# Attention without a barrier before it: query units in the output projection's run-out, memory keys first

### What does this kernel compute?

```python
def memory_attend(h, mem_k, mem_v, w_mq, w_mo):
    q = (h @ w_mq).reshape(bsz, seq, MEM_HEADS, MEM_HD)
    s = jnp.einsum('blhd,bmhd->bhlm', q, mem_k) * (MEM_HD ** -0.5)
    pr = jax.nn.softmax(s, axis=-1)
    o = jnp.einsum('bhlm,bmhd->blhd', pr, mem_v)
    return o.reshape(bsz, seq, MEM_HEADS * MEM_HD) @ w_mo

def decoder_layer(...):
    y, ... = parallel_mixer(rms_norm(x, norm_mix), ...)      # ends with concatenate([c, d]) @ w_out
    x = x + y
    x = x + memory_attend(rms_norm(x, norm_mem_q), mem_k, mem_v, w_mq, w_mo)
    x = x + swiglu(rms_norm(x, norm_ffn), w_gate, w_up, w_down)
```

### What was edited?

Barrier 3, between the output projection and attention, is gone, and the later ones are numbered anew. Query units 0 to 5 are made in the three run-out steps of the output projection, units 6 and 7 after them; the units use other PSUM banks. SyncE asks for the memory keys first, when the last tile's matmuls are done, and for the samples' keys after the last transposes; GpSimd asks for the memory values and half of w_mo at the first of these points. The samples' scores in the attention loop come later: that of sample s in step s + 1, where those of samples 0 and 1 were made before the loop and that of sample s in step s - 2. The samples' gate factors (dve_ds0) are made by VectorE ahead of the barrier in front of the delta stage, and its memsets move one part-step later.

```diff
--- before.py
+++ after.py
@@ -1791,6 +1791,10 @@
         act.e.activation(out=rS[:], in_=rS[:], func=AF.Exp, scale=-0.5).then_inc(*up("act_ds", "rr"))
 
     def dve_ds0(dve):
+        dve.wait_ge(*on("act_g", "sb"))
+        dve.wait_ge(*on("act_g", "eg"))
+        dve.wait_ge(*on("act_g", "eGl"))
+        dve.wait_ge(*on("pe_g", "GT"))
         for a in range(2):
             ins = dve.e.tensor_tensor(out=gbM[:, a, :, :], in0=gbS[:, a, :].unsqueeze(1).to_broadcast([4, 4, NS]),
                                       in1=cst[0:4, C_OH16:C_OH16 + 4].unsqueeze(2).to_broadcast([4, 4, NS]),
@@ -1880,13 +1884,12 @@
                 dve_prep(dve, a, x)
             if ok(a - 2) and x == 3:
                 dve_chain(dve, a - 2, x)
-            if (a, x) == (0, 1):
+            if (a, x) == (0, 2):
                 dve.e.memset(Sst[:], 0.0).then_inc(*up("dve_d", "S0"))
                 dve.e.memset(Sb[:], 0.0).then_inc(*up("dve_d", "Sb0"))
                 for i in range(2):
                     ins = dve.e.memset(TTm[i][:], 0.0)
                 ins.then_inc(*up("dve_d", "TT0"))
-                dve_ds0(dve)
             if (a, x) == (NT + 1, 1):
                 dve_ds1(dve)
         dve_ds2(dve)
@@ -2029,6 +2032,9 @@
                 pe_sq(pe)
             if step == SQ + 1:
                 pe_qtok(pe)
+            if step > NT:
+                for u in range((step - NT - 1) * 2, (step - NT) * 2):
+                    pe_q_unit(pe, u)
 
     def act_out(act):
         for step in range(OS):
@@ -2049,6 +2055,9 @@
                 act_sq(act)
             if step == SQ + 2:
                 act_qtok(act)
+            if step > NT:
+                for u in range((step - NT - 1) * 2, (step - NT) * 2):
+                    act_q_unit(act, u)
 
     def dve_out(dve):
         for step in range(OS):
@@ -2076,21 +2085,27 @@
 
 
     def sp_b(sp):
-        for s in range(2):
+        sp.wait_ge(*on("pe_o", "mm", NT, 1))
+        sp.e.dma_start(out=kmT[:], in_=km_d.rearrange("c p m -> p c m")).then_inc(*up16("kmd"))
+        sp.wait_ge(*on("dve_o", "x1", NT))
+        sp.wait_ge(*on("pe_n", "tp", J2 + NT))
+        for s in range(NS):
             sp_key(sp, s)
-        sp.e.dma_start(out=kmT[:], in_=km_d.rearrange("c p m -> p c m")).then_inc(*up16("kmd"))
-        for s in range(2, NS):
-            sp_key(sp, s)
 
     def pool_b(pool):
+        pool.wait_ge(*on("pe_o", "mm", NT, 1))
         pool.e.dma_start(out=vmem[:], in_=mv_p.rearrange("(m p) c -> p m c", p=128)).then_inc(*up16("vmd"))
         load3(pool, wmo[0][:, :, :], w_mo, 0, 512, "wmo", 0)
 
     def qbank(u):
-        return 5 + u % 3 if u < 8 else 7
+        return (6, 7, 5)[u % 3] if u < 8 else 7
 
     def pe_q_unit(pe, u):
         c, t0 = u % 8, (u // 8) * 512
+        if u == 0:
+            normed(pe, J2 + 4)
+        elif u == 2:
+            pe.wait_ge(*on("dve_o", "x1", NT))
         if u >= 9:
             pe.wait_ge(*on("act_mq", "qa", u - 1))
         elif u >= 3:
@@ -2100,6 +2115,8 @@
 
     def act_q_unit(act, u):
         c, t0 = u % 8, (u // 8) * 512
+        if u == 0:
+            act.wait_ge(*on("pe_o", "mm", NT, 1))
         act.wait_ge(*on("pe_mq", "qa", u))
         act.e.activation(out=qa[:, c, t0:t0 + 512], in_=ps[qbank(u)][:, :], func=AF.Copy,
                          scale=1.0 / 16).then_inc(*up("act_mq", "qa", u))
@@ -2199,8 +2216,9 @@
                          func=AF.Copy).then_inc(*up("act_at", "o", t))
 
     def pe_attn(pe):
-        for u in range(8):
+        for u in range(6, 8):
             pe_q_unit(pe, u)
+        normed(pe, J2 + NT)
         pe.wait_ge(*on("kmd"))
         for step in range(NT + 3):
             if step < NT:
@@ -2215,8 +2233,12 @@
                 pe_q_unit(pe, q_unit_at(step, 1))
 
     def act_attn(act):
-        for u in range(8):
+        for u in range(6, 8):
             act_q_unit(act, u)
+        act.wait_ge(*on("dve_n", "xn", J2 + NT))
+        act.wait_ge(*on("pe_n", "tp", J2 + NT))
+        act.wait_ge(*on("qtd"))
+        act.wait_ge(*on("vnd"))
         for step in range(NT + 3):
             if 0 <= step - 1 < NT:
                 act_at1(act, step - 1)
@@ -2230,15 +2252,14 @@
                 act_q_unit(act, q_unit_at(step, 1))
 
     def dve_attn(dve):
-        dve_score(dve, 0)
-        dve_score(dve, 1)
+        dve.wait_ge(*on("pe_n", "tp", J2 + NT))
         for step in range(NT + 3):
             if step < NT:
                 dve_at0(dve, step)
             if 0 <= step - 1 < NT:
                 dve_at1(dve, step - 1)
-            if step + 2 < NS:
-                dve_score(dve, step + 2)
+            if 0 <= step - 1 < NS:
+                dve_score(dve, step - 1)
 
 
     def sp_key(sp, s):
@@ -2631,11 +2652,10 @@
         pe_delta(pe)
         barrier(pe, 2)
         pe_out(pe)
+        pe_attn(pe)
         barrier(pe, 3)
-        pe_attn(pe)
+        pe_mo(pe)
         barrier(pe, 4)
-        pe_mo(pe)
-        barrier(pe, 5)
         pe_ffn(pe)
 
     def act_program(e):
@@ -2648,11 +2668,10 @@
         act_delta(act)
         barrier(act, 2)
         act_out(act)
+        act_attn(act)
         barrier(act, 3)
-        act_attn(act)
+        act_mo(act)
         barrier(act, 4)
-        act_mo(act)
-        barrier(act, 5)
         act_ffn(act)
 
     def dve_program(e):
@@ -2662,15 +2681,15 @@
         dve_gates(dve)
         dve_qkv(dve)
         dve_kdec(dve)
+        dve_ds0(dve)
         barrier(dve, 1)
         dve_delta(dve)
         barrier(dve, 2)
         dve_out(dve)
+        dve_attn(dve)
         barrier(dve, 3)
-        dve_attn(dve)
+        dve_mo(dve)
         barrier(dve, 4)
-        dve_mo(dve)
-        barrier(dve, 5)
         dve_ffn(dve)
 
     def pool_program(e):
@@ -2687,12 +2706,11 @@
         pool_delta(pool)
         barrier(pool, 2)
         pool_out(pool)
-        barrier(pool, 3)
         pool_b(pool)
         pool_wmo(pool)
+        barrier(pool, 3)
+        pool_probs(pool)
         barrier(pool, 4)
-        pool_probs(pool)
-        barrier(pool, 5)
         pool_ffn(pool)
 
     def stored(sp):
@@ -2713,11 +2731,10 @@
         stored(sp)
         barrier(sp, 2)
         sp_out(sp)
+        sp_b(sp)
         barrier(sp, 3)
-        sp_b(sp)
+        sp_values(sp)
         barrier(sp, 4)
-        sp_values(sp)
-        barrier(sp, 5)
         sp_ffn(sp)
         stored(sp)
```

### What does the profiler show before the change?

The page is one execution under the profiler, slowest core; times in us unless marked ns, Lnnn a source line. Parts: engine busy times, 40 slices in busy tenths (PEclk is TensorE's granted clock), DMA queues, the critical chain, the costliest instruction groups (busy, mean ns, idle before and its releaser), DMA issues.

```text
span 1425.6 us, 26594 instructions; the slowest of 8 cores (1413.7 to 1425.6 us)
## 1 busy us (share of the span) xinstructions
PE 1227.7 (86%) x9590; PEld 677.9 (48%) x9590; DVE 671.1 (47%) x1671; ACT 515.3 (36%) x1059; POOL 166.9 (12%) x170
## 2 busy tenths in 40 slices
PE   1878728999878888979869869979999999999997
PEld 1333314454446676844425544435555445555443
DVE  3334544545535675546639855632322222333355
ACT  4445444333435666533427753321111001111222
POOL 1000011100026665310000000000100000000000
PEclk9999858999978887569879989989999999999999
DMA  9864405200155254537197839646845000962022
GB/s 227 156 141 94 105 26 96 31 1 11 27 84 118 80 102 111 92 90 187 54 231 195 233 93 246 192 76 113 127 77 92 12 1 24 146 121 45 15 118 106
DMA packets 120414, 145.98 MB, mean 102 GB/s; under 512 B 14606, under 2 KB 94750, under 8 KB 120255
## 3 DMA queue, kind: packets, MB, share of 16 engines
q1 hardware_dynamic: 69263, 109.67, 27.7%
q0 software_dynamic: 51024, 34.62, 18.2%
HBM read 160.87 MB, written 19.17 MB: 126 GB/s over the span
## 4 chain that ended last, share of the span: by engine, by line
PE 73%; DMA 8%; DVE 8%; issue 5%; ACT 4%; SPq 1%; DVEq 0%; POOL 0%; ACTq 0%; POOLq 0%
PE ps L403 39%; PE ps L2481 11%; PE ps L404 5%; DMA wsl_m<-w_in 3%; PE ps L1107 3%; DMA kmT_h<-km_d 2%; PE ps L834 2%; PE ps L1722 1%; PE ps L1431 1%; PE ps L466 1%; PE ps L1441 1%; DMA u_d<-upad_bu 1%; PE ps L2332 1%; DVE Kt_at L2264 1%; DMA qb_qb<-q_d 1%
## 5 line engine op out<-in xcount | busy, mean ns | idle before, releaser
L403 PE MATMUL ps<-hT_m,wsl_m 128*128 128x512 bf16 (+1 forms) x840 | 177.7, 351 | 9.9 <-DMA wsl_m<-w_in 6.4
L2463 ACT ACTIVATE sgf_f<-ps 128x416 f32<-128x416 f32 (+1 forms) x110 | 56.6, 514 | 330.4 <-PE ps L404 330.4
L2472 DVE TENSOR_TENSOR aT_f<-ps,sgf_f 128x416 bf16<-128x416 f32 (+1 forms) x110 | 64.7, 588 | 217.6 <-PE ps L404 217.6
L2481 PE MATMUL ps<-wdn_f,aT_f 128*128 128x512 bf16 (+1 forms) x748 | 162.2, 379 | 3.6 <-DVE aT_f L2472 2.1
L403 PE MATMUL ps<-hT_m,wg_f 128*128 128x416 bf16 (+1 forms) x770 | 153.5, 340 | 0.7 <-ACTq L412 0.7
L403 PE MATMUL ps<-hT_m,wu_f 128*128 128x416 bf16 (+1 forms) x770 | 153.5, 340 | 0.0
L2481 PEld LDWEIGHTS ps<-wdn_f,aT_f 128*128 128x128 bf16 (+1 forms) x748 | 71.6, 97 | 93.9 <-issue 9.0
L403 PEld LDWEIGHTS ps<-hT_m,wsl_m 128*128 128x128 bf16 x840 | 72.2, 101 | 86.3 <-issue 24.0
L403 PEld LDWEIGHTS ps<-hT_m,wg_f 128*128 128x128 bf16 x770 | 75.4, 98 | 60.7 <-issue 2.4
L403 PEld LDWEIGHTS ps<-hT_m,wu_f 128*128 128x128 bf16 x770 | 75.6, 98 | 60.0 <-issue 1.4
L2490 DVE TENSOR_TENSOR x_x<-ps,x_x 128x512 f32<-128x512 f32 (+1 forms) x68 | 46.8, 689 | 73.0 <-PE ps L2481 73.0
(11 more groups left out here) (362 smaller groups left out, 2183.9 us busy)
## 6 DMA issues: line engine op xcount, KB each, us to landing
Kt_at<-cmk SPq DMA_DIRECT2D x32, 512.0 KB, 6.0
Vt_as<-cmv SPq DMA_DIRECT2D x32, 512.0 KB, 6.1
Z_bu<-u_d SPq DMA_DIRECT2D x64, 135.0 KB, 3.1
xin_b<-x_p SPq DMA_DIRECT2D x16, 512.0 KB, 10.5
xr_xr<-x_p SPq DMA_DIRECT2D x16, 512.0 KB, 6.3
y_p<-x_x SPq DMA_DIRECT2D x16, 512.0 KB, 2.7
wdn_f<-w_down POOLq DMA_DIRECT2D x4, 1408.0 KB, 19.4
wg_f<-w_gate POOLq DMA_DIRECT2D x10, 512.0 KB, 9.5
```

What stands on the lines that cost most here:

```text
L403: pe.e.matmul(out, lhsT=lhs(kc), rhs=rhs(kc), start=(kc == 0), stop=False)
L2463: act.e.activation(out=sgf[q % 3][:, 0:n], in_=ps[2 * (q % 3)][:, 0:n], func=AF.Silu).then_inc(*up("act_f", "sg", q))
L2472: dve.e.tensor_tensor(out=aT[:, f, t0:t0 + n], in0=ps[2 * (q % 3) + 1][:, 0:n], in1=sgf[q % 3][:, 0:n], op=ALU.mult).then_inc(*up("dve_f", ...
L2481: ins = pe.e.matmul(ps[6 + half][:n, :], lhsT=aT[:, k, t * 128:t * 128 + n], rhs=wdn[half][:, k, :], start=(k == 0), stop=(k == 10))
```

### How fast was the old version?

| what | value |
|---|---|
| median of 3 runs | 1428.76 us (1426.28 to 1430.38) |
| profiled execution, its own time | 1427.6 us |
| its span on the slowest core | 1425.6 us (cores 1413.7 to 1425.6) |
| TensorE busy | 1227.7 us (86%) |
| VectorE busy | 671.1 us (47%) |
| ScalarE busy | 515.3 us (36%) |
| GpSimd busy | 166.9 us (12%) |

### What happened to the run time?

| | before | after |
|---|---|---|
| median of 4 runs | 1429.57 us (1426.28 to 1430.85) | 1413.47 us (1409.88 to 1414.65) |
| profiled execution, its own time | 1427.6 us | 1409.88 us |
| its span on the slowest core | 1425.6 us | 1408.0 us (cores 1392.4 to 1408.0) |
| TensorE busy on that core | 1227.7 us | 1223.0 us |
| VectorE busy | 671.1 us | 669.1 us |

The account below looks back on a forecast made before the run. Around the change the core was taken to wait for data, then VectorE to pace the loop. Start near 719 us plus 106 us puts the next stage near 826, 18 to 19 us earlier, less 1 to 2 for collisions: 1411.5 us (1405 to 1420).

Parts of the forecast that it names:

- the full queue ahead of the memory keys: Before attention: DMA engines full at 211 GB/s with samples' keys; memory keys, asked for at 713.50, take 23.42 us.
- The start, 18 us earlier: Projection's end to attention: TensorE reaches the first scores near 719 us, not 737, with the memory keys already there.
- VectorE's turn: Start of attention: two samples' scores, made before the loop until now, counted only as work moving into it.
- The loop, 106 us: Attention loop: sixteen VectorE-paced steps of 5.87 us, 94 us, plus about 7 and 5, against 107.9 before.
- Filling and emptying: Both ends of the attention loop: about 7 us of its 106 us.
- waits for loads: Attention loop: waiting for sample keys, about 5 us of its 106 us.
- Loads that collide, 1 to 2 us off: Busier DMA queue: colliding loads take 1 to 2 us off the 18 to 19 us gain.
- The gate factors, nothing: Samples' gate factors: under 2 us of VectorE work moved between stretches, counted as no gain.
- The way to the other side, 1439 us: Attention: sixteen samples' loads at 8.7 us each take 139 us from 711, stage ends near 855; slower overall given 0.03.

### Why was the prediction right?

The forecast was 1411.5 us, between 1405 and 1420; the kernel takes 1413.47 us, 16.1 us less than before (ratio 0.9884). The direction was right, and so was the cause it named, the full queue ahead of the memory keys and query units that could be made earlier. Three steps were off: the start and the loop were mis-sized, and VectorE's turn at the start wasn't seen as a wait of its own. That the total still came within 2 us is in part luck, as told below.

**The main cause.** Before, attention could not start until three things had come: the memory keys stood in the DMA queue behind 2.5 MB of samples' keys and queries and took 23.42 us; eight query units waited for a barrier; and VectorE made two samples' scores ahead of the first softmax. The change takes all three away together, and the first normalised probability comes 15.4 us earlier (mean of the cores, measured from the start of the output projection). With only the memory keys put first in the old kernel, TensorE's first scores came 8.6 us earlier and the time stayed (ratio 0.999, 0.9962 to 1.0018). With the samples' scores moved behind them too, it fell by 5 us. The largest step, 11.6 us (some 7 to 16 by the intervals), lies between that kernel and the changed one, which makes six query units in the run-out, without the barrier, and asks for the loads there. In the changed kernel, putting the memory keys back in the queue gave up nearly all (ratio 0.9987), and putting the scores back gave up 7.9 us. So the effects do not add: take one cause away, and another is the last to arrive. Moving the scores alone in the old kernel wasn't run.

**The start, 18 us earlier.** The prediction counted six of eight query units in the run-out and the memory keys ready in time, and had TensorE at the first scores 17 us after the projection's end. The keys were ready (the load took 3.9 us), and on the core it was read from the first scores come 18.6 us after that end. Measured from the first transpose of the output projection, they come 15.7 us earlier on that core and 13.3 us in the mean of the cores (100.8 to 87.5). So 2 us of the 18 were missing on core 0 itself, and another 2 or so because core 0 was not typical: that stretch was 103.1 us long there before, and as little as 98.0 on another core, so less to win.

**VectorE's turn, not in the sum.** The prediction took the first two samples' scores only as work that moves into the loop. They were also a wait at the start. With the scores alone put back, the first row maximum on core 0 comes at 734.39 us and not at 714.52, though TensorE's first scores start at 713.4 as before, and 7.9 us of the gain are lost. As the change did move them, the number didn't suffer.

**The loop, 106 us.** The prediction had VectorE at 5.87 us a step all along, read from the second half of the loop. There it held: 808.37 less 802.51 is 5.86 us. In the first half the chain runs through TensorE, with its query units, at 5.79 us a step (749.02 less 743.23), so the 94 us for sixteen steps came out all the same. Filling and emptying were put at 7 us and waits for loads at 5, and the loop was to get 1 to 2 us shorter. (By its own terms the next stage would begin at 719 plus 106, or 825 us, and not 826; that is a slip of 1 us.) The loop got longer: from the first scores to the next stage's first full matmuls it is 110.6 us on core 0, against 106 forecast and 107.9 before; to the transposes of the next stage 108.7 us in the mean of the cores, against 106.2 before. The short term was filling and emptying: on core 0 10.9 us pass from the first scores to VectorE's first key product and 4.8 from its last to the next stage, 15.7 us and not 7. The waits for samples' queries were 4.3 us there. VectorE, which used to do two scores while it waited, now stands idle for 8.09, 3.51 and 1.25 us before its first key product, 12.9 us. A sample's query that is 12.74 us on its way, from 780.89, is still on the chain, but VectorE's longest single wait for a query is 4.0 us.

**Loads that collide, 1 to 2 us off.** The prediction took this off its 18 to 19 us for a busier queue, which left 17. The net in attention is 10.8 us in the mean of the cores (first transposes of the output projection to those of the next stage: 207.0 to 196.2), well under that. The total was closer because other stretches of the profiled executions are shorter too: 1.7 us from the end of z to the output projection, 1.6 after attention, which no run explains, and 4.5 ahead of anything that was changed, which is scatter between executions. The mean of the cores over all timed executions fell by 14.6 us (1418.2 to 1403.6), and the slowest core by 16.1. About 12 us are shown by stage; the rest isn't settled. So the forecast was nearer than its terms were, and that part is luck. That loads collided, as the 1 to 2 us had it, no run shows or rules out.

**The gate factors, nothing.** The samples' gate factors, made ahead of the delta stage's barrier now, were counted at nothing. Borne out by the medians, but for another reason. The prediction called them under 2 us of VectorE work moved. They were a wait: TensorE stood for 5.5 to 6.0 us behind VectorE's memsets and factors, on every core. With that wait gone, the stretch up to the output projection is shorter by about 1 us and not by 6 (means of 225.6 and 224.7 us over profiles that scatter by more than that). Other waits grow in its place: for w_mk's slice, up to 3.4 us a core, and on core 0 for a result of ScalarE, 5.9 us where it was 2.2; that these alone take up the time isn't shown. With the factors put back the median was 1413.6 us, against 1413.5; an earlier single time was 1420.7, and the intervals allow up to some 8 us.

**The way to the other side, 1439 us.** The strongest case for a slower kernel asked that each sample's keys take 8.7 us to load, as the second sample's had, so that sixteen of them stretch attention. That was the price of the full queue at the start, not of the stream: the key products of all 16 samples on core 0 start within 94 us (724.2 to 818.3), with 4.3 us of waiting for queries.

**The clock.** On core 0 the granted clock was 0.65 between the projection's end and the barrier and 0.76 in the 26 us behind it; with query units in the run-out it is 1.00, which is 2.4 GHz throughout, from 695 to 760 us. The idle time had cost speed as well: the first seven matmuls of a query unit behind the first scores took 2.99 us before and 1.51 now. Part of the clock is given back later: in the second half of the loop core 0 had 0.91 before and has 0.75 now, and from 48 us behind the first scores to the transposes of the next stage the mean of the cores was 0.89 and is 0.83. The rows on core 0, first before and then after, each time a piece of the chain (start, duration) and then stretches (window, length, busy time of the engines, granted clock, DMA share, GB/s):

```profile
739.03 2.99 PE ps L403 x7
702.00:711.00 9.00, 4.08 (x34) 2.65 (x32) 6.24 (x11) 3.27 (x6) 0.57 (x1) 0.65 0.04 2
784.00:845.00 61.00, 43.66 (x417) 31.07 (x415) 45.24 (x198) 45.17 (x117) 1.50 (x2) 0.91 0.55 145
```

```profile
714.41 1.51 PE ps L403 x7
760.00:824.00 64.00, 46.33 (x386) 34.10 (x390) 51.34 (x237) 43.43 (x114) 1.73 (x2) 0.75 0.74 190
```

The Trainium skill, in Perfetto Trace Analysis under Matmul Optimizations, says that "the matmul engine dynamically scales power based on utilization", so that matmuls should run in unbroken batches; the trace agrees, with 0.65 and 0.76 where TensorE was busy for 4.08 us of 9 and 15.42 of 26, and 1.00 where it was busy for 57.53 of 65 (695 to 760 us).

Not separated by any run: the barrier's own meeting and the place of the query units. They went together, and with everything else of the change in place they are worth what lies between the old kernel with memory keys first and scores later (ratio 0.9965) and the changed kernel (0.9884), 11.6 us, less what the gate factors give; in that kernel the loads are also asked for only behind the barrier. The first normalised probability comes only 5.2 us earlier between these two (102.5 to 97.3), and where the rest of the 11.6 arises isn't shown.

### What carries over to other kernels?

When a stage starts late, list all that its first step needs (operands from TensorE, a load, the turn of each engine in its own program) with the time of each arrival: taking the last one away gains at most the gap to the second last, and less where the cure puts the second last back. Here 8.6 us at the memory keys gave no gain clear of noise: VectorE's own turn was next, 5.25 us ahead on one core, and a query moved behind the keys in the queue used that up. A small load that everyone waits for goes ahead of a stream in the queue, and work of a busy engine that isn't needed yet goes behind the step that is; a run-out with free TensorE time is the place for the next stage's first matmuls. Read such a wait on several cores before pricing it.

### What did the runs show of the hardware?

The same load of 512 KB of memory keys, issued by SyncE, took 23.42 us with four keys and two queries ahead of it and two GpSimd loads beside it, 10.65 us with the four keys and two queries ahead but GpSimd's loads started earlier, and 3.9 us on core 0 (7.0 on core 1) with nothing ahead, GpSimd's loads following half a microsecond later. The load of the memory values, issued by GpSimd, went from 13.5 to 6.6 us as well, though it is in another queue. The Trainium skill, in DMA: Bandwidth & Descriptors under Issuing engines are not separate DMA queues, says that issuing from several engines saves only the time of issuing; the traces agree, since the GpSimd load too was slow beside SyncE's.

Cores of one execution, with one program, differed by 14 us in the length of one loop (90 to 104 us between the first and the last softmax, with the memory keys first and the scores later behind the old barrier, in an execution 10 us over that kernel's median), and by 7 us in the changed kernel (89.8 to 96.5 us). Why the first spreads more wasn't found.
